# Sample scores of the odd layers in two-bank PSUM tiles, one exponential for 1024 queries

**Trace summary.** How to read it: one execution, slowest core, us unless ns; L and a number is a source line. 1 busy time by engine, 2 the same in 40 slices (tenths; PEclk the granted TensorE clock), 3 DMA queues, 4 the chain that set the end, 5 groups by cost and what they waited for, 6 DMA issues and landing times.

```text
span 2443.9 us, 38189 instructions; the slowest of 8 cores (2428.3 to 2443.9 us)
## 1 busy us (share of the span) xinstructions
PE 2311.9 (95%) x13082; PEld 1117.5 (46%) x13082; DVE 1165.8 (48%) x1815; ACT 1184.9 (48%) x2115; POOL 400.1 (16%) x675
## 2 busy tenths in 40 slices
PE   3698899999999999999999999999999999999999
PEld 1454344445444544344444544444554454334444
DVE  2555453544446533264445645664454653335443
ACT  3564571533436478663234446653353647863111
POOL 3111211211102411022101211121210140000000
PEclk9799899999999999999999999999999999999999
DMA  9665899897543664479764588778855155343444
GB/s 193 113 113 114 154 170 165 129 166 125 96 72 53 117 121 70 78 122 177 141 115 78 83 146 157 141 127 147 143 103 83 28 99 87 53 83 84 77 78 112
DMA packets 95306, 275.56 MB, mean 113 GB/s; under 512 B 18704, under 2 KB 28304, under 8 KB 95120
## 3 DMA queue, kind: packets, MB, share of 16 engines
q0 software_dynamic: 74960, 238.88, 58.6%
q1 hardware_dynamic: 20160, 34.25, 4.7%
HBM read 500.27 MB, written 11.67 MB: 209 GB/s over the span
## 4 chain that ended last, share of the span: by engine, by line
PE 84%; DMA 8%; issue 2%; ACT 2%; DVE 1%; POOL 1%; DVEq 0%; ACTq 0%; POOLq 0%; SPq 0%
PE psall L719 84%; DMA WC<-ada_w 2%; DMA arena<-rpbx 2%; DMA arena<-ada_w 1%; DMA WC<-mlp_w 1%; DMA nav_out<-NT 1%; ACT arena L743 1%; ACT RS L743 1%; DMA arena<-mlp_w 1%; DVE NT L765 0%; PE psall L727 0%; POOL RT L754 0%; ACT hT L743 0%; DVE arena L765 0%; POOL hT L788 0%
## 5 line engine op out<-in xcount | busy, mean ns | idle before, releaser
L719 PE MATMUL psall<-arena 128*128 128x512 bf16 (+8 forms) x3896 | 814.5, 353 | 24.9 <-ACT arena L743 8.6
L743 ACT ACTIVATE arena<-psall 128x512 bf16<-128x512 f32 (+4 forms) x745 | 416.7, 579 | 671.6 <-PE psall L719 654.2
L719 PE MATMUL psall<-hT,WC 128*128 128x512 bf16 x2608 | 613.3, 383 | 24.9 <-ACT hT L743 12.4
L765 DVE SCALAR_TENSOR_TENSOR yT<-psall,mod,yT 128x512 f32<-128x512 f32 x480 | 359.0, 750 | 471.6 <-PE psall L719 470.8
L719 PEld LDWEIGHTS psall<-arena 128*128 128x128 bf16 (+1 forms) x3896 | 357.3, 98 | 432.9 <-issue 88.2
L719 PE MATMUL psall<-hT,arena 128*128 128x512 bf16 x2072 | 472.1, 380 | 0.5
L765 DVE SCALAR_TENSOR_TENSOR arena<-psall,arena 128x512 bf16<-128x512 f32 x384 | 264.5, 690 | 418.9 <-ACT arena L743 416.9
L719 PEld LDWEIGHTS psall<-hT,WC 128*128 128x128 bf16 x2608 | 253.5, 98 | 323.6 <-issue 45.5
L719 PE MATMUL psall<-arena,WC 128*128 128x512 bf16 x1408 | 326.5, 381 | 6.7 <-DMA WC<-mlp_w 5.5
L719 PEld LDWEIGHTS psall<-hT,arena 128*128 128x128 bf16 x2072 | 200.9, 98 | 236.0 <-issue 8.8
L743 ACT ACTIVATE arena<-psall,rkS 128x512 bf16<-128x512 f32 x320 | 194.8, 693 | 40.2 <-PE psall L719 39.6
(11 more groups left out here) (84 smaller groups left out, 1132.6 us busy)
## 6 DMA issues: line engine op xcount, KB each, us to landing
WC<-mlp_w POOLq DMA_DIRECT2D x128, 512.0 KB, 6.7
arena<-mlp_w POOLq DMA_DIRECT2D x128, 512.0 KB, 6.2
WC<-ada_w POOLq DMA_DIRECT2D x88, 512.0 KB, 7.9
WC<-even_w_in POOLq DMA_DIRECT2D x36, 512.0 KB, 7.8
arena<-rpbx SPq DMA_DIRECT2D x64, 240.0 KB, 6.0
WC<-even_w_out POOLq DMA_DIRECT2D x16, 512.0 KB, 6.9
WC<-odd_w_in POOLq DMA_DIRECT2D x16, 512.0 KB, 7.4
WC<-odd_w_out POOLq DMA_DIRECT2D x16, 512.0 KB, 6.3
```

The lines of the kernel that those rows point to most:

```text
L719: h.matmul(R(out), lhsT=R(lhsT), rhs=R(rhs), start=start, stop=stop, skip_group_check=skip))
L743: return lambda h: h.activation(out=R(out), in_=R(in_), func=func, **kw)
L765: P.add("dve", [lambda h: h.scalar_tensor_tensor(out=R(out), in0=R(in0), scalar=scalar, in1=R(in1), op0=op0, op1=op1)], reads, writes, vdu ...
```

**Old kernel.**

| | before |
|---|---|
| time, median of 3 runs | 2439.92 us (2439.6 to 2441.52) |
| profiled execution, its own time | 2445.41 us |
| its span, slowest core | 2443.9 us |
| cores' spans | 2428.3 to 2443.9 us |
| TensorE matmul busy | 2311.9 us, 95% |
| ScalarE busy | 1184.9 us, 48% |
| VectorE busy | 1165.8 us, 48% |
| chain that ended last | TensorE 84%, DMA 8%, ScalarE 2%, VectorE 1% |

**Task.**

```python
def dense_attn(q, k, v):
    # q (B, Lq, H, d), k (B, Lk, H, d), v (B, Lk, H, dv); bidirectional softmax attention
    ...
        s = jnp.einsum('bqhd,bkhd->bhqk', qb, k).astype(jnp.float32) * scale
        p = jax.nn.softmax(s, axis=-1).astype(v.dtype)
        return jnp.einsum('bhqk,bkhd->bqhd', p, v)
...
            k_s, vs = mla_kv(ckvs, kpes, w_kv_b[i], mla_k_norm[i])
            qs = rope_heads(qs, cos, sin)
            k_s = rope_heads(k_s, cos, sin)
            kc, vc = mla_kv(cache_mla_ckv[:, i], cache_mla_kpe[:, i], w_kv_b[i], mla_k_norm[i])
            att_s = dense_attn(qs, jnp.concatenate([kc, k_s], axis=1),
                               jnp.concatenate([vc, vs], axis=1)).reshape(Bs, Ls, MLA_HEADS * V_DIM)
            mix_s = jnp.concatenate([ps, att_s], axis=-1) @ odd_w_out[i]
...
        yp = yp + g1p * mix_p
        ys = ys + g1s * mix_s
        yp = yp + g2p * sq_relu_mlp(modulate(yp, norm2_g[l], sh2p, sc2p), mlp_w1[l], mlp_w2[l])
        ys = ys + g2s * sq_relu_mlp(modulate(ys, norm2_g[l], sh2s, sc2s), mlp_w1[l], mlp_w2[l])
```

**Change tried.** In the odd layers' sample attention a score tile has two banks (0 and 1, or 2 and 3) and holds both blocks of 512 queries. Two matmuls fill it, one exponential of 1024 columns empties it into a `Pr` slot of 1024 columns (three slots in place of six), and two matmuls read that slot. The accumulators move from banks 3 and 4 to 4 and 5. The pooling steps of the sample group and the modulation that runs beside an odd layer's sample attention are kept to banks 6 and 7. The context MLP's zone stays 5, 6 and 7 in every layer.

```diff
         SC = [0, 1, 2]
         AC = [3, 4]
+        AC2 = [4, 5]
+        MI2 = [6, 7]
         MI = [5, 6, 7]
...
-            pt = bank(MI)
+            pt = bank(MI2 if l % 2 == 0 and part == "A" else MI)
...
-                ar, zone = Arena(SZ, SZ + PZ), MI
+                ar, zone = Arena(SZ, SZ + PZ), (MI if l % 2 == 0 else [5, 6, 7])
...
-            Pr = ax.ring(6 if S else 4, (128, 512), BF16, "Pr" + n_)
+            Pr = ax.ring(3 if S else 4, (128, 1024 if S else 512), BF16, "Pr" + n_)
...
             def pool_step(k, g, key):
-                pt = bank(MI)
+                pt = bank(MI2 if S else MI)
...
-                p2 = bank(MI)
+                p2 = bank(MI2 if S else MI)
...
             for h in range(8):
-                accs = [bank(AC) for _ in range(2)]
+                accs = [bank(AC2) for _ in range(2)]
                 for c in range(10):
                     kb = 0 if c < 2 else 1 + (c - 2) // 4
+                    n = (h * 10 + c) * 2
+                    s_ = Tl(P, P.banks, 2, [0, 2])
+                    MMG([(s_[:, u * 512:(u + 1) * 512], KT[:, h, c * 128:(c + 1) * 128], QT[:, h, u * 512:(u + 1) * 512], True, True)
+                         for u in range(2)], [bK(h, kb)] + bKR(kb) + bQ, [s_.b], key=25 + (n - 4) * 0.03)
+                    p_ = Tl(P, Pr)
+                    P.key = 25 + n * 0.03
+                    ACT(p_[:], s_[:], AF.Exp, [s_.b, brk[c]], [p_.b], scale=rk[:, c, h:h + 1])
                     for u in range(2):
-                        n = (h * 10 + c) * 2 + u
-                        s_ = bank(SC)
-                        MMG([(s_[:], KT[:, h, c * 128:(c + 1) * 128], QT[:, h, u * 512:(u + 1) * 512], True, True)],
-                            [bK(h, kb)] + bKR(kb) + bQ[u * 4:u * 4 + 4], [s_.b], key=25 + (n - 4) * 0.03)
-                        p_ = Tl(P, Pr)
-                        P.key = 25 + n * 0.03
-                        ACT(p_[:], s_[:], AF.Exp, [s_.b, brk[c]], [p_.b], scale=rk[:, c, h:h + 1])
-                        MMG([(accs[u][:], vo(c, h), p_[:], c == 0, c == 9, True)], [p_.b, bV[c], bones], [accs[u].b])
+                        MMG([(accs[u][:], vo(c, h), p_[:, u * 512:(u + 1) * 512], c == 0, c == 9, True)],
+                            [p_.b, bV[c], bones], [accs[u].b], key=25 + (n + u) * 0.03)
```

**Forecast.** TensorE, busy 95% of the span, was taken to set the time. Shorter exponentials would give 5 to 6 us, double tiles take part back, MLP banks about balance: 2440 less 4 us, 2436 us, range 2422 to 2454.

**After the run.** Change in run time: -0.43%.

The changed kernel takes 2435.31 us, the median of 14 runs, against 2441.65 us for the kernel before. The ratio is 0.9957 with a 95% interval of 0.9947 to 0.9966: 0.43% faster, 8 to 13 us, with 10.5 us at its centre. The ratio compares only executions in which neither die was disturbed, which the two medians do not, so their difference (6.3 us) is smaller.

A forecast was written before the change was run, and what follows sets the result against it.

The forecast's parts named there:

- a gain can come only from those two stretches: Odd layers' sample scores: TensorE, busy 95% of the span, falls short there, with ScalarE nearly as full.
- 0.18 us less of ScalarE for a pair of exponentials: Odd layers' sample attention: one exponential of 1024 columns replaces two of 512, 80 pairs and 15 us of ScalarE a layer.
- 5 to 6 us of it on the path: Exponential-paced ends of both odd layers: some 15 pairs a layer count, 3 us each layer.
- 1.03 us for a wide exponential in a row of them: ScalarE: 1.115 us for 1024 columns with scale vector, about 1.03 back to back if overlap is the same 0.085 us.
- have run out: Layer 1, 980 to 1000 us: no context MLP tiles left, only 51 matmuls against 94, about 9 us.
- the term for the MLP and its banks: Odd layers: the fourth score bank slows the MLP, leaving work for the empty end; gives about what it costs.
- a slice at the end of layer 3: End of layer 3's stretch: a smaller hole than layer 1's, 80 matmuls.
- The way to the other side: Mixed stretch: one MLP bank left, tiles wait for exponential, square and product, TensorE idles; near 2452 us; slower: 0.28.
- a gain of over 0.2%: Whole kernel: faster by over 0.2%, chance 0.45; within 0.2%, 0.27; slower, 0.28.

**Why the prediction was right in direction and too small in size.**

The main cause of the gain is the order of the work, not the shorter exponential. Before, in the stretch of layer 1's sample attention, one finished tile of the context MLP waited 21.8 us for its square, behind 28 exponentials in ScalarE's fixed order. The MLP's next matmuls read the result of that square, so TensorE had only attention, which is paced by ScalarE's exponentials: 51 matmuls in 20 us where a full slice holds 92 to 94. With the kernel before and nothing changed in the source but the priority of those squares and the products behind them, the ratio is 0.9960 (0.9945 to 0.9974); the whole change gives 0.9957 (0.9947 to 0.9966).

Below, TensorE's lost time is the time that the stretches of the sample attention in the two odd layers, 1 and 3, take beyond what their matmuls need at 2.4 GHz, from one execution of each kernel.

- The prediction said that TensorE bounds the kernel and that a gain can come only from those two stretches. The gain did come from there: TensorE's lost time fell from 31.2 to 17.3 us, 13.9 us, for the 10.5 us that the ratio gives.
- It forecast 0.18 us less of ScalarE for a pair of exponentials and 5 to 6 us of it on the path, where only the stretches' ends count. The saving measured 0.15 us (194.8 to 170.9 us over 160 pairs). The sum took 1.03 us for a wide exponential in a row of them, and their busy time gave 1.07 us each. With each wide exponential made by two instructions of 512 columns in the same order, TensorE lost 4.0 us more, and 4.0 us again in a second order. So this term had nearly its size, but in part by luck: in the changed kernel's order none of the 4.0 us can be seen at the ends of the stretches.
- The step that was wrong is the sentence that the context MLP's tiles "have run out" from 980 to 1000 us, the hole of layer 1, and with it the term for the MLP and its banks, "about as much as it costs", that is, zero. The MLP had not run out; one finished tile waited for its square. In the changed kernel no square waits over 6.6 us; the slice with 51 matmuls in layer 1 went to 92, and one with 75 in layer 3 to 100. With the same banks and the same wide instruction, but an order laid out as if that instruction were as slow as two, TensorE lost 34.0 us against 17.3 us and the ratio was 1.0013 (1.0000 to 1.0026), no gain. So between these two the order is worth 16.7 us of lost time, four times the 4.0 us of the instruction.
- The MLP can run out all the same. In layer 1 with that slow order it was used up 18 us before the attention ended, and about 10 us were lost there with no square waiting over 5 us.
- The prediction read only the hole of layer 1 and a slice at the end of layer 3 (80 matmuls). The hole from 2080 to 2100 us (75 matmuls) it missed, and closing that one gave over 7 us. At the end of layer 3 the MLP had not run out before either: two finished tiles waited 12.3 and 9.1 us for their squares, until the exponentials were done. There the change gave little, 7.7 us lost before and 6.6 us after. No square waits there any more, but TensorE still waits for MLP weights from DMA (1.10 us, 1.72 us before) and for the division behind the last head (2.65 us, 2.38 us before).
- The way to the other side, that an MLP with fewer banks would leave TensorE idle (2452 us, a figure given without its working), did not come true. With nothing but the banks divided as in the change, tiles and exponentials as before, the kernel was faster, ratio 0.9977 (0.9964 to 0.9991).
- The prediction gave a gain of over 0.2% the largest chance, 0.45, and it came. 2436 us against a median of 2435.31 us looks exact, but that is luck: the forecast gain was 4 us and the one measured from the ratio is 10.5 us. The sign was right, the size less than half, and most of the gain came through the term that had been put at zero.

How the change came to its order is shown in part. The order is laid out from the durations that the scheduler is told and from the free banks: with the banks alone 4.6 of the 13.9 us of lost time come back, and with the longer duration told, none. Why a given duration puts a square at one place and not at another was not traced. Much of it may be chance of this one layout. What the double tiles cost by themselves, and what the fourth score bank gives, was not separated either.

**What to carry to other kernels.**

When TensorE has a stretch with too few matmuls while a second kind of work should fill it, look for the last instruction of that work and for what its result waits for. Here one square of 0.6 us on ScalarE kept the MLP's matmuls back for 24 us, and TensorE lost about 10 us of them. Work whose result frees TensorE should go ahead of work that only paces it; with the squares put first the kernel gained as much as by the whole change, though holes stayed at the ends of the two stretches (6.0 and 5.8 us), where the MLP's work was used up too early. A changed duration or bank can move such an instruction in either direction without anyone aiming at it. So test a faster instruction in the same order, and the new order with the slow instruction, before giving it the credit.

**What the runs showed of the hardware that was not expected.**

- An exponential of 1024 columns out of two banks takes 1111 ns and one of 512 takes 693 ns, so a pair costs 275 ns more by the single durations. By total busy time it is only 0.15 us a pair (194.8 to 170.9 us over 160), since neighbours overlap, by about 0.1 us whatever their width: from start to start two short ones in a row take 0.57 us and two wide ones 1.01 us (medians over all neighbours), and a pair of short ones overlaps twice where a wide one overlaps once.
- TensorE's granted clock was 0.83 in the hole of 980 to 1000 us of the kernel before, where it had 51 matmuls, and 1.00 in the same slice after, with 92: between its two levels of 1.2 and 2.4 GHz, it was granted the lower one for part of a slice in which it kept waiting for ScalarE. It stayed at 1.00 in the slice of 75 matmuls, so not every hole costs clock.
- TensorE can be shown busy for 18.53 of 20 us and yet be a fifth short of its work: 75 matmuls of 512 columns, where a full slice holds 94.
